# Router and shared expert with tokens stationary, and a reordered start of the expert stage, in a two-layer fp32 block

## Chip, cores and metric

The kernel runs on one core of a Trainium2 chip. The metric is device time in microseconds of one launch, the median of the runs shown.

## What is computed

Two layers, each with a token mixing part (three kinds of attention, gated and merged) and a mixture-of-experts part. 256 tokens, model width 1024, 64 experts of width 256, one shared expert of width 256, all in fp32. Cut to what matters here:

```python
u = x * (1 + sc2) + sh2
scores = sigmoid(u @ w_router)                      # 256 x 64
biased = scores + router_bias
# 8 groups of 8 experts: sum of the two best of each, the 4 best groups kept
# of those groups the 8 best experts by biased
w = scores[chosen] / sum(scores[chosen]) * 2.5
routed = sum over chosen e of w_e * (silu(u @ w_gate[e]) * (u @ w_up[e])) @ w_down[e]
shared = (silu(u @ ws_gate) * (u @ ws_up)) @ ws_down
x = layer_norm(ALPHA * x + (1 + g2) * (routed + shared))
```

## The kernel before

The program is written engine by engine, with semaphores set and awaited by hand. The order of each engine's work is the order of its program text, so what stands behind a waiting instruction on its engine waits too. `KD` is 8 (blocks of 128 of the model width), `KF` 2, `NT` 2 (tiles of 128 tokens), `S` 256 tokens, `E` 64, `F` 256. `uT` holds the modulated activations with the model width on partitions; `pb` is the PSUM, eight banks of 512 fp32 columns.

An fp32 matmul is issued as two passes, and each pass has its own load of the stationary block, so a `contract` over 8 blocks is 16 passes.

**Weights.** SP loads everything but the experts into a ring of six units (`load_item`, L380), each item behind the work that used its units before (`used`, L352). The items around the change are the router's weights (one unit, L412), the shared expert's gate and up (two units, L403), its down weights (L407), and then the second norm's rows and the last but one expert (L400, L408), issued after the first two pairs of experts. The experts are loaded in pairs into two slots (`load_pair`, L414), a slot's next pair as soon as TensorE has freed it (`gu_free`, `wd_free`).

**One layer.** Projections, attention, branches, `mix_out` (L664), the first layer norm on VectorE (`norm`, L1271), a transpose of the normed rows (`transpose_x`, L497), and the modulation into `uT`, by half on VectorE (`modulate`, L1127) and ScalarE (`modulate_hi`, L902). From there the changed stretch:

- TensorE, `router` (L677): tokens are stationary (128 x 128 of `uT`), the router's 64 columns move. Then it waits for ScalarE's exponential (`er_ready`, L685).
- TensorE, gate of the shared expert (`gate_or_up`, L687): here the weights are stationary and the 256 tokens move, so the result has the hidden width on partitions.
- VectorE, `route` (L1306): sigmoid's denominator and reciprocal, bias, the two best of each group, the four best groups, the group mask added group by group (L1331), the eight best experts, `chosen`, the gates.
- TensorE, `places` (L700): with triangular and all-ones matrices it counts each token's place in its expert's list, from `chosen`.
- TensorE, up of the shared expert, and beside it VectorE's `crowding` (L1360): the places and a flag that tells whether an expert has over 64 tokens.
- All engines load the flag into a register and branch (L880 to L885). With these inputs the branch is `compact` (L744); `all_tokens` isn't run.
- `compact` on TensorE: 16 transposes of `uT` back to token rows (L746), the second half behind the shared expert's `sh_h`; ScalarE copies them out as a high part (L986), VectorE subtracts to a low part (L1454). Then the shared down product (`shared_down`, L710), the gathers for the first pairs of experts, and 32 steps, each with one pair of experts: gather, turn, scatter, down, up.

In `compact`, the gathers multiply `u_half` (the high and low parts of the token rows) by `choose`, a matrix that VectorE makes from the places.

Of the kernel before, what the change touches and what calls it, by code (L numbers as in the profile page):

```python
# [28 lines left out]
P = 128  # L29
# [5 lines left out]
def build(nc, x, cT, ada_w, adaT_b, ada_b, w_in, ik_gb, w_br_a, w_br_b, w_br_c, w_out, ln_gb,  # L35
# [38 lines left out]
    for l in range(L):  # L74
# [31 lines left out]
    with ExitStack() as ctx:  # L106
# [92 lines left out]
        hT = hbuf[:, 0:KF * S].rearrange("p (k n) -> p k n", k=KF)  # L199

# [13 lines left out]
        UTOK_BANK = (0, 2)  # L214
# [60 lines left out]
        sh_gate_done = sem("sh_gate_done")  # L275
        sh_gu_done = sem("sh_gu_done")
        sh_sig = sem("sh_sig")
        sh_h = sem("sh_h")
# [72 lines left out]
        def _(sp):  # L351
            def used(item):  # L352
# [27 lines left out]
            def load_item(item):  # L380
# [22 lines left out]
                elif kind == "sh_gu":  # L403
                    for m, w in enumerate((ws_gate, ws_up)):
                        sp.dma_start(dst[:, m * UNIT:(m + 1) * UNIT], w[l].rearrange("(p k) c -> p (k c)", k=KD)).then_inc(s, 16)
# [5 lines left out]
                else:  # L411
                    sp.dma_start(dst[:, 0:KD * E], w_router[l].rearrange("(p k) c -> p (k c)", k=KD)).then_inc(s, 16)  # L412
# [81 lines left out]
        def _(pe):  # L494
# [182 lines left out]
            def router(l):  # L677
                wait_item(pe, l, ("router", 0))
                w = ring_ap(l, ("router", 0))[:, 0:KD * E].rearrange("p (k c) -> p k c", k=KD)
                pe.wait_ge(uT_lo, 2 * l + 2)  # L680
                pe.wait_ge(uT_hi, 2 * l + 2)
                for t in range(NT):
                    ins = contract(pb[:, 2, t * E:(t + 1) * E], lambda k: uT[:, k, t * P:(t + 1) * P], lambda k: w[:, k, :], KD)
                ins.then_inc(router_done, 1)
                pe.wait_ge(er_ready, l + 1)  # L685
# [14 lines left out]
            def places(l):  # L700
# [3 lines left out]
                mm(pb[:, 3, 0:E], before[:], sel[:, 0, :], start=True, stop=True)  # L704
                mm(pb[:, 3, E:2 * E], before[:], sel[:, 1, :], start=True, stop=False)
                mm(pb[:, 3, E:2 * E], ones[:], sel[:, 0, :], start=False, stop=True)
# [904 lines left out]
```

## Time and profile before

| | us |
|---|---|
| median of 3 runs (1972.0 to 1972.67) | 1972.04 |
| the profiled execution, its own time | 1974.67 |
| its span in the profile | 1972.9 |
| TensorE matmul busy | 1846.0 (94%) |
| VectorE busy | 770.1 (39%) |
| ScalarE busy | 323.0 (16%) |
| mean granted TensorE clock | 0.926 of full speed |

The profiled execution is 2.6 us above the median, and 1.8 us of it lie outside the span. A clock of 1.00 is TensorE's level of 2.4 GHz, 0.50 its level of 1.2 GHz. Engines in the views: PE is TensorE's matmuls, PEld its loads of stationary blocks, DVE VectorE, ACT ScalarE, SPq the DMA issues of SP. A time at the head of a row is microseconds from the span's start.

### The profile page before, as it was taken

The page shows a single profiled execution, that of the slowest core. Times are in us where ns is not written, and L with a number is a line of the kernel's source. Part 1 is how long each engine was busy: PE and PEld are TensorE (multiplying, and loading weights), DVE is VectorE, ACT ScalarE, POOL GpSimd, SP SyncE. Part 2 cuts the span into 40 slices and gives each one's busy share as a digit, 9 for nine tenths or more (in the row PEclk, how much of TensorE's full clock was granted, in tenths as well). Part 3 has the DMA queues.
Part 4 walks back from the last instruction along what each step waited for, and adds up shares of the span by engine and source line. Part 5 has one row for each costly group of instructions (what it writes and reads, how often), then busy time and mean ns, then how long its engine had stood idle before and what let it go on. Part 6 is the DMA issues. An engine that isn't in the chain of part 4 may idle for free.

```text
span 1972.9 us, 22413 instructions
## 1 busy us (share of the span) xinstructions
PE 1846.0 (94%) x8468; PEld 1121.1 (57%) x8468; DVE 770.1 (39%) x2019; ACT 323.0 (16%) x761; POOL 53.1 (3%) x117
## 2 busy tenths in 40 slices
PE   2999899998999999999979979999889999999994
PEld 2867458875544444454457745788464445444442
DVE  5355233444333333333243423344343333333334
ACT  0010331000111111111111023200011111111110
POOL 0000120000000000000000002100000000000001
PEclk9989659998999999999988975899989999999998
DMA  9534504664799999999633350087279999999990
GB/s 360 181 120 149 192 0 154 228 242 193 289 420 422 422 421 422 422 422 422 273 138 133 128 213 0 28 287 262 96 315 385 421 422 422 422 422 422 422 421 28
DMA packets 122126, 549.47 MB, mean 279 GB/s; under 512 B 5456, under 2 KB 8144, under 8 KB 72144
## 3 DMA queue, kind: packets, MB, share of 16 engines
q1 hardware_dynamic: 96752, 497.90, 62.6%
q10 hardware_dynamic: 24736, 48.63, 6.8%
q0 software_dynamic: 576, 2.10, 0.3%
q8 instruction: 41, 0.67, 0.1%
q14 instruction: 21, 0.17, 0.0%
HBM read 547.56 MB, written 1.05 MB: 278 GB/s over the span
## 4 chain that ended last, share of the span: by engine, by line
PE 92%; DVE 3%; DMA 1%; ACTq 1%; ACT 1%; issue 1%; POOL 0%; SPq 0%; DVEq 0%; POOLq 0%
PE pb L510 38%; PE pb L784 22%; PE pb L820 12%; PE pb L807 6%; PE pb L610 3%; PE pb L632 2%; PE pb L620 2%; PE pb L524 1%; ACTq L966 1%; PE pb L533 1%; PE pb L633 1%; DVE acc L1116 1%; PE pb L795 1%; PE pb L598 1%; PE pb L797 1%
## 5 line engine op out<-in xcount | busy, mean ns | idle before, releaser
L784 PE MATMUL pb<-experts,ring 128*64 128x512 f32 x2016 | 450.4, 593 | 1.8 <-DVE ring L1425 1.8
L510 PE MATMUL pb<-uT,ring 128*128 128x256 f32 (+1 forms) x1664 | 390.1, 392 | 7.3 <-DMA rbias<-in_router_bias 4.9
L510 PEld LDWEIGHTS pb<-uT,ring 128*128 128x128 f32 (+1 forms) x1664 | 324.3, 196 | 59.5 <-issue 8.2
L784 PEld LDWEIGHTS pb<-experts,ring 128*64 128x64 f32 x2016 | 147.7, 137 | 283.2 <-issue 283.2
L820 PE MATMUL pb<-experts,ring 128*64 128x512 f32 x1008 | 233.9, 599 | 0.9 <-ACT ring L891 0.9
L1434 DVE TENSOR_TENSOR ring<-ring,pb 128x256 f32<-128x256 f32 x64 | 27.0, 422 | 373.0 <-ACT ring L1002 373.0
L1451 DVE SCALAR_TENSOR_TENSOR y_half<-pb,gate_of,y_half 128x512 fp32r<-128x512 f32 x128 | 96.1, 751 | 184.9 <-ACT y_half L1012 184.9
L510 PEld LDWEIGHTS pb<-choose,u_half 128*128 128x128 f32 x1024 | 126.1, 190 | 49.6 <-issue 49.6
L820 PEld LDWEIGHTS pb<-experts,ring 128*64 128x64 f32 x1008 | 67.8, 136 | 128.7 <-issue 127.3
L510 PE MATMUL pb<-choose,u_half 128*128 128x256 f32 x1024 | 139.5, 290 | 0.0
L807 PE MATMUL pb<-y_half,unchoose 128*128 128x512 f32 x512 | 134.2, 404 | 0.9 <-DVE y_half L1451 0.9
L1012 ACT ACTIVATE y_half<-pb,gate_of 128x512 fp32r<-128x512 f32 x128 | 87.9, 687 | 277.6 <-PE pb L820 277.6
L1116 DVE SCALAR_TENSOR_TENSOR acc<-experts,silu_c,acc 128x512 f32<-128x512 f32 x140 | 105.0, 750 | 3.5
L807 PEld LDWEIGHTS pb<-y_half,unchoose 128*128 128x128 f32 x512 | 91.4, 189 | 19.8 <-DVE y_half L1451 1.8
L510 PE MATMUL pb<-experts,ring 128*128 128x256 f32 x384 | 93.0, 386 | 0.9 <-ACT experts L891 0.9
L1002 ACT ACTIVATE ring<-pb 128x256 f32<-128x256 f32 x64 | 24.5, 383 | 399.9 <-PE pb L784 399.9
L510 PE MATMUL pb<-ring,uT 128*128 128x64 f32 (+2 forms) x320 | 85.2, 433 | 4.0 <-ACT uT L907 4.0
L510 PEld LDWEIGHTS pb<-experts,ring 128*128 128x128 f32 x384 | 73.3, 192 | 14.5 <-issue 3.8
L891 ACT COPY ring<-pb 128x256 f32<-128x256 f32 (+1 forms) x128 | 61.3, 479 | 119.3 <-PE pb L510 62.2
L1234 DVE SCALAR_TENSOR_TENSOR yacc<-pb,masks 128x384 f32<-128x384 f32 x48 | 26.7, 556 | 117.0 <-PE pb L610 117.0
L610 PE MATMUL pb<-experts 64*128 64x128 f32 (+1 forms) x192 | 70.9, 528 | 1.5 <-ACT experts L891 1.3
L510 PEld LDWEIGHTS pb<-ring,uT 128*128 128x128 f32 x320 | 53.0, 220 | 31.8 <-issue 31.2
(158 smaller groups left out, 1406.0 us busy)
## 6 DMA issues: line engine op xcount, KB each, us to landing
experts<-in_w_gate SPq DMA_DIRECT2D x62, 2048.0 KB, 11.2
experts<-in_w_up SPq DMA_DIRECT2D x62, 2048.0 KB, 15.7
experts<-in_w_down SPq DMA_DIRECT2D x62, 2048.0 KB, 13.4
ring<-in_w_in SPq DMA_DIRECT2D x26, 2048.0 KB, 10.2
experts<-in_ada_w ACTq DMA_DIRECT2D x20, 2048.0 KB, 14.7
ring<-in_ada_w SPq DMA_DIRECT2D x4, 2048.0 KB, 13.8
ring<-in_w_br_a SPq DMA_DIRECT2D x4, 1024.0 KB, 11.1
ring<-in_w_br_b SPq DMA_DIRECT2D x4, 1024.0 KB, 14.2
```

Of the source, the lines that this page charges most:

```text
L510: ins = mm(dst, lhs(k), rhs(k), start=(k == 0), stop=(k == n - 1))
L610: ins = mm(pb[:, SCORE_BANK[i % 3], KOFF[t]:KOFF[t] + KEYS[t]], qT[br][r:r + DH, h // 2, t * P:(t + 1) * P], kT[br][r:r + DH, (h // 2 if b ...
L620: ins = nc.tensor.transpose(pb[:, 2 + i % 2, m * P:(m + 1) * P], lg[:, i % 4, m * P:(m + 1) * P], ident[:])
L632: mm(o, v[:, 0, c:c + DH], pT[:, i % 2, 0:S], start=True, stop=False)
L784: ins = mm(pb[64 * e:64 * e + 64, 2, :], xg[:, k % HALF_K, o:o + CAP], expert(l, slot, e, last)[:, 0:2, k * F:(k + 1) * F], start=(k == 0) ...
L807: ins = mm(pb[:, 4 + 2 * half + t, :], unchoose[:, parity, t * P:(t + 1) * P], y_half[:, part, half * 512:(half + 1) * 512], start=False, ...
L820: ins = mm(pb[64 * e:64 * e + 64, half, :], hgT[:, k, CAP * e:CAP * (e + 1)], expert(l, slot, e, last)[:, 2, k * D + half * 512:k * D + (h ...
L891: return nc.scalar.copy(dst, src)
L1012: nc.scalar.mul(y_half[:, 0, half * 512:(half + 1) * 512], pb[:, half, :], gate_of[:, 0:1])\
L1116: ins = v.scalar_tensor_tensor(a, w[:, k, :], silu_c[:, 1, k:k + 1], a, ALU.mult, ALU.add)
L1434: link(v.tensor_tensor(sig, sig, pb[:, 2, 0:F], ALU.mult))
L1451: v.scalar_tensor_tensor(y_half[:, 1, o], pb[:, half, :], gate_of[:, 0:1], y_half[:, 0, o].bitcast(F32), ALU.mult, ALU.subtract).then_inc( ...
```

## The change

- The router's, the gate's and the up weights are loaded side by side into three units of the ring, 576 columns for each of the 8 blocks: one item, three transfers.
- Tokens are stationary for all of them. One group of products per token tile covers router and gate together (64 + 256 = 320 columns), a second one up (256 columns). Results have tokens on partitions; `places` comes after up. The wait for `er_ready` on TensorE is gone.
- The shared expert's hidden rows are made by VectorE with tokens on partitions (`shared_h`), turned by four transposes on TensorE, and copied by ScalarE to `hT`.
- The 16 token transposes go first, into banks 4 to 7, with ScalarE's copy and VectorE's subtraction of the second token tile ahead of the router's work and of the affine step, and of the first tile behind the shared expert's gate and up.
- Routing: ScalarE gives tanh(x/2) instead of exp(-x), so that one operation on VectorE makes the sigmoid; the group mask is added by one operation for each token tile, with a broadcast operand, in place of 16 for both.

```diff
-        items += [(l, "wout", 0), (l, "ln", 0), (l, "router", 0), (l, "sh_gu", 0), (l, "sh_d", 0),
+        items += [(l, "wout", 0), (l, "ln", 0), (l, "sh_in", 0), (l, "sh_d", 0),
...
-    N_UNITS = {"br": 1, "ln": 1, "router": 1, "sh_d": 1, "scratch": 1, "expert": 3}
-    N_DMAS = {"sh_gu": 2, "ln": 2, "scratch": 0, "expert": 3}
+    N_UNITS = {"br": 1, "ln": 1, "sh_in": 3, "sh_d": 1, "scratch": 1, "expert": 3}
+    N_DMAS = {"sh_in": 3, "ln": 2, "scratch": 0, "expert": 3}
...
-        UTOK_BANK = (0, 2)
+        UTOK_BANK, PLACE_BANK, SHARED_T_BANK = (4, 6), 3, 0
+        SHW = E + 2 * F
...
-                elif kind == "sh_gu":
+                elif kind == "sh_in":
                     sp.wait_ge(sh_gu_done, l + 1)
-                elif kind == "router":
-                    sp.wait_ge(router_done, l + 1)
...
+                elif kind == "sh_in":
+                    to = dst[:, 0:KD * SHW].rearrange("p (k c) -> p k c", k=KD)
+                    for w, c0, c1 in ((w_router, 0, E), (ws_gate, E, E + F), (ws_up, E + F, SHW)):
+                        sp.dma_start(to[:, :, c0:c1], w[l].rearrange("(p k) c -> p k c", k=KD)).then_inc(s, 16)
...
+            def u_tokens(l):
...
                 pe.wait_ge(uT_lo, 2 * l + 2)
                 pe.wait_ge(uT_hi, 2 * l + 2)
+                for t in (1, 0):
+                    for k in range(KD):
+                        o = (k % 4) * P
+                        ins = nc.tensor.transpose(pb[:, UTOK_BANK[t] + k // 4, o:o + P], uT[:, k, t * P:(t + 1) * P], ident[:])
+                    ins.then_inc(utok_done[l], 1)
...
+            def router_and_gate(l):
+                wait_item(pe, l, ("sh_in", 0))
+                w = shared_in(l)
+                for t in range(NT):
+                    ins = contract(pb[:, t, 0:E + F], lambda k: uT[:, k, t * P:(t + 1) * P], lambda k: w[:, k, 0:E + F], KD)
                 ins.then_inc(router_done, 1)
-                pe.wait_ge(er_ready, l + 1)
+
+            def shared_up(l):
+                w = shared_in(l)
+                for t in range(NT):
+                    ins = contract(pb[:, 2 + t, 0:F], lambda k: uT[:, k, t * P:(t + 1) * P], lambda k: w[:, k, E + F:SHW], KD)
+                ins.then_inc(sh_gu_done, 1)
...
             def shared_down(l):
+                pe.wait_ge(sh_tok, l + 1)
+                h = h_rows.rearrange("p (t f) -> p t f", t=NT)
+                for t in range(NT):
+                    for k in range(KF):
+                        ins = nc.tensor.transpose(pb[:, SHARED_T_BANK, k * S + t * P:k * S + (t + 1) * P], h[:, t, k::KF], ident[:])
+                ins.then_inc(sh_turned, 1)
+                pe.wait_ge(utok_ready[l], NT)
                 pe.wait_ge(sh_h, l + 1)
...
             def compact(l):
 
-                for t in (1, 0):
-                    if t == 0:
-                        pe.wait_ge(sh_h, l + 1)
-                    for k in range(KD):
-                        o = (k % 4) * P
-                        ins = nc.tensor.transpose(pb[:, UTOK_BANK[t] + k // 4, o:o + P], uT[:, k, t * P:(t + 1) * P], ident[:])
-                    ins.then_inc(utok_done[l], 1)
                 shared_down(l)
-                pe.wait_ge(utok_ready[l], NT)
...
-                router(l)
-
-                wait_item(pe, l, ("sh_gu", 0))
-                w = ring_ap(l, ("sh_gu", 0)).rearrange("p (q k c) -> p q k c", q=2, k=KD)
-                gate_or_up(0, w[:, 0]).then_inc(sh_gate_done, 1)
+                u_tokens(l)
+                router_and_gate(l)
+                shared_up(l)
                 places(l)
-                gate_or_up(1, w[:, 1]).then_inc(sh_gu_done, 1)
...
+                act.wait_ge(utok_done[l], 1)
+                u_high(1)
                 act.wait_ge(router_done, l + 1)
-                nc.scalar.activation(rt[:, 0, :, :], pb[:, 2, 0:NT * E].rearrange("p (t e) -> p t e", t=NT), ACT.Exp,
-                                     scale=-1.0).then_inc(er_ready, 1)
-                act.wait_ge(sh_gate_done, l + 1)
-                nc.scalar.activation(eh[:], pb[:, 0, :], ACT.Sigmoid).then_inc(sh_sig, 1)
+                nc.scalar.activation(rt[:, 0, :, :], pb[:, 0:NT, 0:E], ACT.Tanh, scale=0.5).then_inc(er_ready, 1)
+                nc.scalar.activation(eh[:].rearrange("p (t f) -> p t f", t=NT), pb[:, 0:NT, E:E + F], ACT.Sigmoid).then_inc(sh_sig, 1)
+                act.wait_ge(sh_gu_done, l + 1)
+                u_high(0)
+                act.wait_ge(sh_turned, l + 1)
+                cp(hT.rearrange("p k n -> p (k n)"), pb[:, SHARED_T_BANK, :]).then_inc(sh_h, 1)
                 act.wait_ge(flag_ready, l + 1)
...
-                sigmoid_den(sc)
+                link(v.tensor_scalar(sc, sc, 0.5, 0.5, ALU.mult, ALU.add))
...
-                for g in range(G):
-                    for t in range(NT):
-                        ins = v.tensor_scalar(gm[:, t, g * G:(g + 1) * G], biased[:, t, g * G:(g + 1) * G],
-                                              gs[:, 2, t, g:g + 1], None, ALU.add)
+                for t in range(NT):
+                    ins = v.tensor_tensor(gm[:, t, :].rearrange("p (g e) -> p g e", g=G),
+                                          biased[:, t, :].rearrange("p (g e) -> p g e", g=G),
+                                          gs[:, 2, t, :].unsqueeze(2).to_broadcast([P, G, E // G]), ALU.add)
...
+            def shared_h(l):
+
+                a = eh[:].rearrange("p (t f) -> p t f", t=NT)
+                dve.wait_ge(sh_sig, l + 1)
+                link(v.tensor_tensor(a, a, pb[:, 0:NT, E:E + F], ALU.mult))
+                dve.wait_ge(sh_gu_done, l + 1)
+                v.tensor_tensor(h_rows.rearrange("p (t f) -> p t f", t=NT), a, pb[:, 2:2 + NT, 0:F], ALU.mult).then_inc(sh_tok, 1)
+                dve.wait_ge(sh_tok, l + 1)
...
                 modulate(2 * l + 1)
+                u_low(l, 1)
                 affine(2 * l)
...
                 crowding(l)
-                dve.wait_ge(sh_sig, l + 1)
-                ffn_h(link, sh_h, sh_gu_done, l + 1)
-                dve.wait_ge(sh_h, l + 1)
+                shared_h(l)
+                u_low(l, 0)
```

## Rows read from the trace of the kernel before

**Rows 1.** The page: the chain that ended last, share of the span by engine.
```profile
PE 92%; DVE 3%; DMA 1%; ACTq 1%; ACT 1%; issue 1%; POOL 0%; SPq 0%; DVEq 0%; POOLq 0%
```
**Rows 2.** Busy times of one expert step: PE, PEld, DVE, ACT, POOL, clock, DMA.
```profile
800.00:814.86 14.86, 14.86 (x80) 7.16 (x78) 5.89 (x20) 2.71 (x5) 0.00 (x0) 1.00 1.01 422
```
**Rows 3.** The chain in order of time, layer 0: start us, us, what.
```profile
479.17 7.08 PE pb L510 x32
...
486.60 9.38 PE pb L510 x32
...
496.82 0.22 PE pb L708 x2
497.04 6.97 PE pb L510 x32
504.01 2.07 issue
506.08 1.97 PE pb L751 x16
508.05 10.78 PE pb L510 x48
```
**Rows 4.** The same chain, layer 1.
```profile
1433.15 7.08 PE pb L510 x32
...
1440.58 8.56 PE pb L510 x32
...
1457.17 2.38 issue
1459.55 2.82 PE pb L751 x16
1462.38 11.62 PE pb L510 x48
```
**Rows 5.** Busy times by stretch, as in rows 2; the clock is third from the end.
```profile
477.40:491.10 13.70, 11.56 (x43) 10.47 (x44) 10.25 (x43) 4.47 (x7) 0.00 (x0) 0.50 1.01 425
...
1429.80:1443.40 13.60, 11.49 (x47) 10.37 (x47) 9.19 (x28) 4.77 (x7) 0.00 (x0) 0.50 1.01 426
...
1460.50:1463.90 3.40, 3.40 (x13) 2.37 (x12) 2.15 (x8) 2.02 (x2) 0.00 (x0) 0.50 1.00 328
```
**Rows 6.** Timeline, VectorE, layer 0: start us, us, engine, line, operation, idle before.
```profile
478.20 4.74 DVE L1300 TENSOR_TENSOR xs<-xs,ring 128x1024 f32<-128x1024 f32 x4
...
486.58 0.23 DVE L1249 TENSOR_SCALAR rt<-rt 128x128 f32<-128x128 f32 x1 [2.97 <-ACT rt L1056]
486.84 0.95 DVE L1250 RECIPROCAL rt<-rt 128x128 f32<-128x128 f32 x1
...
490.68 2.23 DVE L1333 TENSOR_SCALAR rt<-rt,gscore 128x8 f32<-128x8 f32 x16
...
493.85 0.23 DVE L1343 TENSOR_SCALAR rt<-rt 128x128 f32<-128x128 f32 x1
...
497.87 0.15 DVE L1368 TENSOR_SCALAR flag<-gsum 128x1 int32<-128x1 f32 x1
...
504.12 0.69 DVE L1358 TENSOR_TENSOR hbuf<-eh,pb 128x512 f32<-128x512 f32 x1 [5.37 <-PE pb L510]
...
508.26 1.23 DVE L1456 TENSOR_TENSOR u_half<-pb,u_half 128x1024 fp32r<-128x1024 f32 x1 [3.45 <-ACT u_half L891]
```
**Rows 7.** The same timeline, ScalarE: a table load, copies, and the copy of 512 columns.
```profile
479.05 1.28 ACT L1056 ACT_TABLE_LOAD   x1
...
507.21 1.93 ACT L891 CAST u_half<-pb 128x1024 fp32r<-128x1024 f32 x2 [10.60 <-PE pb L751]
...
515.90 0.59 ACT L891 COPY ring<-pb 128x512 f32<-128x512 f32 x1 [6.76 <-PE pb L510]
```
**Rows 8.** The issue of the up weights, by tile: duration ns, start us.
```profile
L405 SPq DMA_DIRECT2D ring<-in_ws_up x1: 431/431/431, 436.6 to 436.6; - x1
```
**Rows 9.** DMA issues of that stretch: KB, us to landing.
```profile
ring<-in_ws_up SPq DMA_DIRECT2D x1, 1024.0 KB, 7.0
```

More of the change, by code:

```diff
@@ L274, in build @@
         er_ready = sem("er_ready")
-        sh_gate_done = sem("sh_gate_done")
         sh_gu_done = sem("sh_gu_done")
         sh_sig = sem("sh_sig")
+        sh_tok = sem("sh_tok")
+        sh_turned = sem("sh_turned")
         sh_h = sem("sh_h")
@@ L703, in places @@
                 pe.wait_ge(chosen, l + 1)
-                mm(pb[:, 3, 0:E], before[:], sel[:, 0, :], start=True, stop=True)
-                mm(pb[:, 3, E:2 * E], before[:], sel[:, 1, :], start=True, stop=False)
-                mm(pb[:, 3, E:2 * E], ones[:], sel[:, 0, :], start=False, stop=True)
-                mm(pb[:, 3, 2 * E:3 * E], ones[:], sel[:, 0, :], start=True, stop=False)
-                mm(pb[:, 3, 2 * E:3 * E], ones[:], sel[:, 1, :], start=False, stop=True).then_inc(placed, 1)
-            def shared_down(l):
+                mm(pb[:, PLACE_BANK, F:F + E], before[:], sel[:, 0, :], start=True, stop=True)
+                mm(pb[:, PLACE_BANK, F + E:F + 2 * E], before[:], sel[:, 1, :], start=True, stop=False)
+                mm(pb[:, PLACE_BANK, F + E:F + 2 * E], ones[:], sel[:, 0, :], start=False, stop=True)
+                mm(pb[:, PLACE_BANK, F + 2 * E:F + 3 * E], ones[:], sel[:, 0, :], start=True, stop=False)
+                mm(pb[:, PLACE_BANK, F + 2 * E:F + 3 * E], ones[:], sel[:, 1, :], start=False, stop=True).then_inc(placed, 1)
+            def shared_down(l):
+                pe.wait_ge(sh_tok, l + 1)
[5 more added lines that the diff above has]
+                pe.wait_ge(utok_ready[l], NT)
                 pe.wait_ge(sh_h, l + 1)
@@ L985, in compact @@
                 _, _, sig, _, hgT, _ = scratch(l)
-                for t in (1, 0):
-                    act.wait_ge(utok_done[l], NT - t)
-                    cp(u_half[:, t, 0].rearrange("p k c -> p (k c)"), pb[:, UTOK_BANK[t]:UTOK_BANK[t] + 2, :].rearrange("p b n -> p (b n)"))\
-                        .then_inc(utok_hi[l], 1)
                 def gathered(four, half, count):
@@ L1245, in normalise @@
                 v.reciprocal(rden[:, i % 4, :], esum[:, i % 4, :]).then_inc(den_ready, 1)
-            def sigmoid_den(a, link=link):
-                link(v.tensor_scalar(a, a, 1.0, None, ALU.add))
-                link(v.reciprocal(a, a))
             def merge(l):
@@ L1350, in route, with ffn_h, u_low @@
                 link(ins)
-            def ffn_h(link, done, up_done=None, value=None):
+            def ffn_h(link, done):
                 a = eh[:]
                 link(v.tensor_tensor(a, a, pb[:, 0, :], ALU.mult))
-                if up_done is not None:
-                    dve.wait_ge(up_done, value)
                 v.tensor_tensor(hT.rearrange("p k n -> p (k n)"), a, pb[:, 1, :], ALU.mult).then_inc(done, 1)
+            def shared_h(l):
[5 more added lines that the diff above has]
+                dve.wait_ge(sh_tok, l + 1)
+            def u_low(l, t):
+                dve.wait_ge(utok_hi[l], NT - t)
+                v.tensor_tensor(u_half[:, t, 1].rearrange("p k c -> p (k c)"),
+                                pb[:, UTOK_BANK[t]:UTOK_BANK[t] + 2, :].rearrange("p b n -> p (b n)"),
+                                u_half[:, t, 0].bitcast(F32).rearrange("p k c -> p (k c)"), ALU.subtract).then_inc(utok_ready[l], 1)
             def crowding(l):
@@ L1452, in step @@
                                                ALU.mult, ALU.subtract).then_inc(y_ready[l], 1)
-                for t in (1, 0):
-                    dve.wait_ge(utok_hi[l], NT - t)
-                    v.tensor_tensor(u_half[:, t, 1].rearrange("p k c -> p (k c)"),
-                                    pb[:, UTOK_BANK[t]:UTOK_BANK[t] + 2, :].rearrange("p b n -> p (b n)"),
-                                    u_half[:, t, 0].bitcast(F32).rearrange("p k c -> p (k c)"), ALU.subtract).then_inc(utok_ready[l], 1)
-                    if t == 1:
-                        choice(0)
+                choice(0)
                 dve.wait_ge(sh_down, l + 1)
```

19 lines of the change are left out of this document (8 added, 11 removed).

## Prediction

> **What bounds the kernel now.** I read the page first: the chain that ended last is 92% TensorE [rows 1]. So the time is the sum of TensorE's stages and of the gaps between them, and an edit counts only where it shortens that string. Next, one step of the expert loop: over 14.86 us TensorE is busy 14.86 us at full clock, and the DMA share is 1.01 [rows 2]. The loop leaves nothing to a change that stands ahead of it, except an earlier start. Its own loads are no fixed timetable either: each is issued when TensorE frees a buffer, so the stream moves with TensorE.
>
> The changed stretch runs, in each layer, from the moment uT is complete to the start of the expert work. In the chain of layer 0 [rows 3] it reads: router 7.08, 0.35 for ScalarE's exponential, gate 9.38, placing 1.06 (to 497.04), up 6.97, a gap of 2.07 in which TensorE loads the flag and branches, 16 token transposes 1.97, then the shared down product from 508.05. From 479.17 to 508.05 that is 28.88 us. Layer 1 [rows 4] has 7.08, 8.56, a gap of 2.38 and transposes of 2.82, and takes 29.23 us (1433.15 to 1462.38).
>
> The third view is the **granted clock** [rows 5]. The wait for the layer norm leaves TensorE idle, and both layers enter the stretch at 0.50, the 1.2 GHz level. It stays there for the whole router and for the first 4.5 us (layer 0) or 2.8 us (layer 1) of the gate, until 491.1 and 1443.4. So 11.9 and 10.2 us of this stretch run at half speed, and half of each (6.0 and 5.1 us) is lost. In layer 1 the clock falls a second time after the 2.38 us gap, from 1460.5 to 1463.9, and costs 1.7; after the 2.07 us gap of layer 0 it does not.
>
> **The change, part by part** (durations from the profiled execution: span 1972.9, its own time 1974.67, 2.6 above the median 1972.04; I work with differences and subtract them from the median).
>
> Router and gate. The router is 32 passes of 64 columns in 7.08 us, 221 ns each at half clock, while a placing pass, also of 64 columns, takes 110 ns at full clock (0.22 for two): such a pass lasts as long as loading its stationary block. A pass of 256 columns takes 218 ns at full clock (up, 6.97 over 32). The change turns 32 + 32 passes into 32 of 320 columns: 218 x 320/256 = 272 ns, 8.7 us at full clock, against 3.5 + 7.0 = 10.5. Saved: 1.8 per layer. The 0.35 between router and gate also goes, as nothing waits there now. Together 2.1.
>
> Transposes first. The 16 cost the same as before (109 ns a start at full clock, 1.75 us, 1.97 with the end of the last). They no longer stand behind the branch, and their split into halves does not either: ScalarE's copies (1.0 each) and VectorE's subtractions (1.23 each [rows 6]) for the second token tile go beside router and gate, which last at least 8.7 us. Queued behind the new VectorE wait for the first ScalarE copy are the affine step, the next turn's preparation and the routing: late by some 5 us (copy done 2.9 us after uT, subtraction 4.2, then 4.74 of affine [rows 6] and under 1 of preparation, done 9.8 in at most), while the routing's input comes some 12 us in. SP's wait for the affine step guards a load that is not issued before up ends. Cost 0. If router and gate ended less than 9.8 us after uT, the routing would pay the rest.
>
> Routing on VectorE. Add and reciprocal (0.23 + 0.95, with gaps 1.21) become one operation of 0.23; 16 operations of 8 columns (2.23) become two of 64 columns with a broadcast operand. No row has one; at the 0.23 that 128 columns take without it, the two are 0.46 at most, and were a broadcast twice as dear, 0.9. I take 0.46, as the columns are half as many. From 486.58 to the chosen experts at 494.08 it was 7.5 us [rows 6]; it becomes 4.8. It starts when router and gate end and is covered by up's 6.97: 5.1 with ScalarE's activation, 1.9 us to spare. Cost 0. The old chain would be 0.9 late, so the shortening is what lets up stand ahead of placing.
>
> ScalarE's tables. In this trace each of the two loads takes 1.28 and runs before the wait for its data [rows 7]; I charge nothing. The Trainium skill, ScalarE: Activation LUTs, "What ACT_TABLE_LOAD costs", puts a switch at about 2.66 us with its drain; by that price, with the load behind the router's end, the chosen experts would be 0.8 late per layer and the total 1.6 worse. This trace shows a load ahead of the wait, so the sum keeps zero.
>
> The tail, where the change **adds** a wait. Before, up's 6.97 hid the way from placing to flag. Now up stands ahead, and after placing TensorE waits: for the flag (0.98 from the last placing pass [rows 3, 6]), for its load and branch (2.07 or 2.38 before, some of which may be draining; at least 1.5 I take, as the shared product, two VectorE operations of 0.69, ends 1.46 after the flag), four transposes with the end of the last 0.6, ScalarE's copy of 512 columns 0.6, semaphores 0.1 [rows 6, 7]. From the end of placing to the down product that is 3.8 to 4.7; I take 4.2, nearer to the rows of 2.07. VectorE's last subtraction ends 3.75 after placing and stays just inside. Before, the same way was 2.07 + 1.97 = 4.04.
>
> At full clock throughout, the stretch would be 1.75 + 8.7 + 6.97 + 1.06 + 4.2 + 0.1 = 22.8 us, against 28.88 - 6.0 = 22.9 now. So **without the clock the change is worth nothing**: what merging saves, the exposed tail takes. The gain is the clock's.
>
> The clock. Before, it rose 2.8 to 4.5 us into the wide matmuls, and the router's narrow ones never raised it. Now the narrow ones are gone. If the transposes do as well as wide matmuls, it rises 2.8 to 4.5 us after uT; if they do nothing, after 3.5 us of transposes at half clock, 6.3 to 8.0. Ends 2.8 and 8.0; I take 5.4, since the transposes of layer 0 at 506.08 stood between gaps and held the full clock, while nothing shows them raising it. Loss 2.7 instead of 6.0 and 5.1.
>
> The second fall. After placing TensorE is now idle for 2.6 to 3.4 us, does four transposes, and is idle again for 0.7: a longer gap than the 2.38 that brought the clock down in layer 1. I charge both layers 1.7, as in that layer [rows 4, 5]. The Trainium skill, TensorE: Matmul & The Clock Gate, "HAM oscillation", warns that waits between bursts of matmuls bring the throttle back each time: it speaks against this change, and by that the trace of layer 1 agrees.
>
> Sum. Layer 0: 28.88 before; after 22.8 + 2.7 + 1.7 = 27.2: 1.7 less. Layer 1: 29.23 + 0.84 (its down product was partly at half clock, 11.62 against 10.78) = 30.07 before, 27.2 after: 2.9 less. Together 4.6: in the profiled execution's terms 1974.67 to 1970.1, and on the median 1972.04 to **1967.4**.
>
> Loads. SP issues three transfers as before and behind the same event; the router's rows arrive now as 1,024 pieces of 256 bytes instead of 128 of 2 KB. The last of the three was issued at 436.6 and landed after 7.0 us [rows 8, 9], over 35 us ahead of use. What small pieces cost is in no row; five times the 7.0 would still be hidden. POOL's queue is untouched.
>
> **The rivals.** 0.2% of this kernel, 3.9 us, is about what a measurement tells from no change.
>
> (a) The clock comes back late: transposes and first wide matmuls count for less, rise after 8.0 us. 1.3 lost per layer: 2.0 faster, 1970.0. For: no row shows transposes raising the clock. Against: they held it at 506.08. Chance 0.22.
>
> (b) **Slower**: after the new gap the half clock does not last 3.4 us but as long as after the layer norm, 13.7 us [rows 5]. That costs 6.85 instead of 1.7 in both layers, 10.3 more: 1977.7. It decides from the point where the half clock behind the gap lasts over 8.0 us. For: the gap is longer than any here. Against: the 13.7 us held 7 us of narrow matmuls, and the dense down product brought layer 1 back at once. Chance 0.06.
>
> (c) The weight stream sets the pace, the share being 1.01, and the earlier start is waited away: 1972.0. Against: TensorE has no gap in a step. Chance 0.06.
>
> (d) No second fall: the load and branch take the short end and the clock holds, as in layer 0 before. 3.4 more: 1964.0. Chance 0.06.
>
> My forecast has 0.60; its own spread from tail (0.5 either way per layer) and clock (1.3) is 1965 to 1969.5. The range takes in (a) and (d): 1964.0 to 1971.5. Faster by over 0.2% (below 1968.1): 0.51 of the forecast's 0.60 and (d), 0.57. Within: 0.09, (a), (c): 0.37. Slower: 0.06.
>
> **What would show it.** In the profile after: 32 router-and-gate passes, most at about 272 ns; clock back to 1.00 some 5 us after the first transpose; placing directly behind up with no gap; then a gap of 2.6 to 3.4 us, and four transposes; half clock for about 3.4 us over the down product; the expert steps unchanged at 14.86. A gap between up and placing would refute the routing's cover, a down product starting over 4.7 us after placing the tail, a half clock of over 8 us at the start of the stretch the clock's share.

## The result and the profile after

The change makes the kernel slower. Its median is 1977.45 us (12 runs, 1974.93 to 1980.6), against 1970.56 for the kernel before (12 runs, 1967.47 to 1973.72): a ratio of 1.0036 [1.0028, 1.0045], 6.9 us more. I had forecast 4.6 less. The profiled execution after has an own time of 1977.23, a span of 1975.4 and a mean clock of 0.927.

The page of after, its span and the busy times:

```profile
span 1975.4 us, 22267 instructions
PE 1837.4 (93%) x8412; PEld 1107.6 (56%) x8412; DVE 764.4 (39%) x1989; ACT 319.3 (16%) x759; POOL 53.1 (3%) x117
```

TensorE is busy 8.6 us less than before, and the span is 2.5 us longer: the loss is idle time. The chain of waits of after, layer 0 (start, length, what; `issue` is time in which the engine waited for nothing that the profile shows):

```profile
476.19 3.65 PE pb L684 x16
479.84 16.29 PE pb L510 x64
496.12 0.17 PE pb L721 x2
...
496.96 0.24 PE pb L725 x2
...
498.01 0.16 DVE flag L1394
...
498.92 0.70 DVE hbuf L1376
499.62 5.56 issue
505.18 1.13 PE pb L732 x4
...
507.03 13.48 PE pb L510 x48
```

and layer 1:

```profile
1433.52 3.62 PE pb L684 x16
1437.14 15.52 PE pb L510 x64
...
1454.55 0.17 DVE flag L1394
...
1456.15 5.41 issue
1461.56 1.13 PE pb L732 x4
...
1463.41 13.15 PE pb L510 x48
```

Much is as forecast: 16 transposes, 64 passes (router, gate and up), placing right behind them. Then come the two rows `issue`, 5.56 and 5.41. VectorE has written the flag at 498.16 and the shared product at 499.62, so everything that the four transposes need exists, and still TensorE starts them only at 505.18: 7.0 us after the flag (6.8 in layer 1). Between placing and the transposes TensorE is idle for 7.98 us, 7.82 in layer 1.

The clock of after (window: length, busy time of PE, PEld, DVE, ACT and POOL with counts, then PEclk, DMA share, GB/s):

```profile
474.43:481.20 6.77, 5.01 (x19) 4.48 (x20) 2.86 (x4) 2.63 (x5) 0.00 (x0) 0.50 1.01 426
481.30:496.90 15.60, 15.60 (x71) 12.48 (x70) 9.71 (x50) 1.51 (x3) 0.00 (x0) 1.00 1.01 422
501.80:511.90 10.10, 6.00 (x10) 2.92 (x11) 0.38 (x3) 0.58 (x1) 0.00 (x0) 0.50 0.88 359
1430.20:1436.90 6.70, 4.96 (x24) 4.58 (x24) 2.25 (x5) 2.94 (x5) 0.00 (x0) 0.50 1.01 428
1457.50:1467.60 10.10, 5.32 (x9) 2.57 (x10) 1.33 (x8) 0.58 (x1) 0.00 (x0) 0.50 0.99 404
800.00:814.86 14.86, 14.86 (x80) 7.16 (x78) 5.56 (x18) 2.72 (x5) 0.00 (x0) 1.00 1.02 423
```

The first half-clock stretch ends 5.1 us after the first transpose in layer 0 and 3.5 us after it in layer 1, where the 16 transposes are still running. The second lasts 10.2 us in both layers. The last row is an expert step, at the 14.86 of [rows 2]: the loop has not changed.

To compare kernels I take, in each profile, the time from TensorE's first operation on the complete uT to the first gather product (514.36 and 1469.50 before, 516.02 and 1472.08 after). It holds everything that the change touches and both falls of the clock.

| | layer 0 | layer 1 | sum | ratio to before, all runs |
|---|---|---|---|---|
| before | 35.2 | 36.4 | 71.5 | 1 |
| after | 39.8 | 38.6 | 78.4 | 1.0036 [1.0028, 1.0045] |

The two stretches explain the whole: 6.9 in the profiles, 6.9 in the medians. The spans differ by only 2.5, since the profiled execution of before lost time elsewhere: it is 4.1 above the median of its 12 runs, its uT of layer 0 is complete 3.0 us later than that of after, and from the first gather to uT of layer 1 it takes 1.3 more, in code that the change leaves as it was.

### The profile page after: what moved, and what is told of

It reads as the page before. It is cut to its first block, busy times and chain, and to the rows that moved or that the text cites. A ratio compares the mean times of both kernels' runs of the same rounds, so it can differ in the third digit from the quotient of the medians.

```text
span 1975.4 us, 22267 instructions
## 1 busy us (share of the span) xinstructions
PE 1837.4 (93%) x8412; PEld 1107.6 (56%) x8412; DVE 764.4 (39%) x1989; ACT 319.3 (16%) x759; POOL 53.1 (3%) x117
## 4 chain that ended last, share of the span: by engine, by line
PE 92%; DVE 3%; DMA 1%; ACTq 1%; issue 1%; ACT 1%; POOL 0%; SPq 0%; DVEq 0%; POOLq 0%
PE pb L510 38%; PE pb L800 22%; PE pb L836 12%; PE pb L823 6%; PE pb L610 3%; PE pb L632 2%; PE pb L620 2%; PE pb L524 1%; PE pb L533 1%; ACTq L979 1%; PE pb L633 1%; DVE acc L1133 1%; PE pb L598 1%; PE pb L811 1%; PE pb L813 1%
## 5 line engine op out<-in xcount | busy, mean ns | idle before, releaser
L510 PE MATMUL pb<-uT,ring 128*128 128x256 f32 (+1 forms) x1536 | 357.1, 389 | 6.6 <-DMA rbias<-in_router_bias 4.9
L510 PEld LDWEIGHTS pb<-uT,ring 128*128 128x128 f32 (+1 forms) x1536 | 295.7, 194 | 55.1 <-issue 8.1
L510 PE MATMUL pb<-ring,uT 128*128 128x512 f32 (+4 forms) x384 | 103.3, 428 | 0.0
L510 PEld LDWEIGHTS pb<-ring,uT 128*128 128x128 f32 x384 | 63.9, 193 | 34.3 <-issue 27.4
L1445 DVE TENSOR_SCALAR ring<-slots,place,gates 128x64 f32<-128x64 f32 x256 | 62.3, 306 | 28.3 <-PE pb L510 28.3
## 6 DMA issues: line engine op xcount, KB each, us to landing
experts<-in_w_gate SPq DMA_DIRECT2D x62, 2048.0 KB, 11.1
ring<-in_w_in SPq DMA_DIRECT2D x26, 2048.0 KB, 10.2
ring<-in_w_br_a SPq DMA_DIRECT2D x4, 1024.0 KB, 11.1
```

The lines of the kernel that those rows point to most:

```text
L510: ins = mm(dst, lhs(k), rhs(k), start=(k == 0), stop=(k == n - 1))
L1445: ins = v.tensor_scalar(weigh[:, t, CAP * e:CAP * (e + 1)], slots[:], column(place, t, e0 + e), column(gates, t, e0 + e), ALU.is_equal, AL ...
```

## The experiments

My theory after reading the trace: the 5.5 us are TensorE's jump over the all-token code, which up's 7 us had hidden. The rivals: the wait for the flag and the register load take them; or the engine is merely idle somewhere else now and the clock does the rest.

### 1 to 3: the branch, the load, the direction of the jump

All three change only TensorE's way from placing to `compact`. The first leaves out, on TensorE, the wait for the flag, the load and the all-token code, the second the branch and the all-token code; the third leaves out nothing, but puts the body that runs directly behind the branch and the other behind it.

```diff
 (1)                                                   (2)
-                pe.wait_ge(flag_ready, l + 1)                          pe.wait_ge(flag_ready, l + 1)
-                crowded = pe.value_load(flag[0:1, 0:1], ...)  ->       pe.value_load(flag[0:1, 0:1], ...)
-                with pe.If(crowded > 0):                      ->       compact(l)
-                    all_tokens(l)
-                with pe.Else():
-                    compact(l)
+                compact(l)
 (3)
-                with pe.If(crowded > 0):
-                    all_tokens(l)
-                with pe.Else():
-                    compact(l)
+                with pe.If(crowded < 1):
+                    compact(l)
+                with pe.Else():
+                    all_tokens(l)
```

> The changed kernel, with TensorE going straight into the compact path: it neither waits for the flag, nor loads it, nor branches (the fallback for over 64 tokens of an expert is left out on TensorE; the other engines keep theirs). In the changed kernel TensorE stands still for 7.98 us (layer 0) and 7.82 us (layer 1) between the last placing pass and the first of the four transposes. Theory J (the cost is TensorE's own load and branch with the instruction fetch behind the jump): what is left is the wait for the shared hidden rows, 2.4 to 2.6 us after placing, and the half clock after the gap is shorter; 11 us from the two gaps and 2 to 4 from the clock, so 1962 to 1966 where the changed kernel has 1977 and the kernel before 1970.6, ratio to before 0.996 to 0.998. Rival W (the wait is for data of another engine, and the branch is quick): the gap stays near 7.9 us and the time near 1977.

> As the first, but TensorE still waits for the flag and loads it into a register, and does not branch on it. If the jump with its fetch is the cost (J): gap 2.5 to 3.2 us after placing, time within 1.5 us of the first kernel. If the load of a register on TensorE is the cost (L): gap 6 to 8 us, time 1974 to 1977. Each carrying half would give a gap of about 5.

> The changed kernel with the two bodies of TensorE's branch exchanged: the compact path stands right behind the branch, the all-token path behind it, nothing left out. J: the branch isn't taken, the code that follows has been fetched in order, and the gap is 2.5 to 3.5 us as in the second kernel; the jump over the all-token path is made at the end of the layer, where TensorE waits for the norm anyway. Time 1962 to 1967, ratio to before 0.996 to 0.998. If any branch on TensorE costs its 7 us, taken or not: gap near 7.9, time near 1977.

Measured: 0.9974 [0.9963, 0.9986], 0.9974 [0.9964, 0.9985] and 0.9974 [0.9962, 0.9986]. All three give back the same 12 us against after. Experiment 2 keeps wait and load and loses nothing, so neither is the cost. Experiment 3 keeps the branch as well and loses nothing, so a branch that falls through costs nothing that shows either (what TensorE waits for last is VectorE's `u_half`). What is left is the **taken jump over the all-token code**. The chain of waits of experiment 3, layer 0:

```profile
475.74 3.65 PE pb L684 x16
479.38 16.29 PE pb L510 x64
...
496.51 0.24 PE pb L725 x2
...
499.19 1.24 DVE u_half L1382
500.43 0.26 issue
500.69 12.71 PE pb L510 x48
```

From the end of placing (496.75) to the down product it is 3.94 us, where I had forecast 4.2; and what comes last is VectorE's subtraction of `u_half`, not the load. The second half-clock stretch is 3.4 us here, as I had taken it (the windows of experiment 3):

```profile
501.40:504.60 3.20, 3.20 (x5) 1.14 (x5) 0.34 (x3) 0.00 (x0) 0.00 (x0) 0.50 1.04 429
1453.70:1456.90 3.20, 3.20 (x5) 1.35 (x4) 0.20 (x2) 0.00 (x0) 0.00 (x0) 0.50 1.03 422
```

### 4: places ahead of up again, in the new kernel

If the jump is hidden behind up again, does the change pay?

```diff
                 router_and_gate(l)
-                shared_up(l)
                 places(l)
+                shared_up(l)
```

(The placing products go into free columns of bank 0, behind one more wait for ScalarE's `sh_sig`.)

> The changed kernel with placing ahead of up again, as it was before (the placing products go to bank 0, columns 320 and on, behind the sigmoid). If the branch takes 7.0 us from the flag, whatever TensorE does meanwhile: TensorE stands still for 5.0 us before placing, up then covers 7 of the 8 us from placing to the resumption, and a gap of 1.0 to 1.6 us is left before the four transposes. Without the clock this is 1.9 us earlier than the changed kernel in each layer; the gap of 5 us can bring the clock down over up and cost 1.7 to 3.5 in each: total 1972 to 1978. If the 7.9 us is made of waits behind placing that need TensorE idle: the gap before the transposes stays over 5 us and the time rises to over 1980.

Measured: 1.0046 [1.0031, 1.0061], no better than after, and a median of 1979.34 where I expected 1972 to 1978. The chain of waits of experiment 4, layer 0, and the window of the half clock:

```profile
494.15 0.66 PE pb L722 x2
...
496.51 9.52 PE pb L510 x32
...
508.45 0.70 PE pb L510
```

```profile
491.30:501.50 10.20, 7.35 (x22) 6.34 (x23) 5.04 (x28) 0.00 (x0) 0.00 (x0) 0.50 0.88 365
```

The jump is hidden now (the transposes start 0.85 us after up), but router and gate had ended at 489.04, and TensorE waits 5.1 us for the routing. The clock falls in that gap, from 491.3 to 501.5, and makes up's 6.97 into 9.52. One gap was exchanged for another; both bring 10.2 us of half clock. So TensorE has to be given work in both places, or the jump must go.

### 5: the same exchange of bodies in the kernel before

```diff
-                with pe.If(crowded > 0):
-                    all_tokens(l)
-                with pe.Else():
-                    compact(l)
+                with pe.If(crowded < 1):
+                    compact(l)
+                with pe.Else():
+                    all_tokens(l)
```

> The kernel before, with only the two bodies of TensorE's branch exchanged, so that the path that runs stands right behind the branch. If the jump's fetch is what the 2.07 and 2.38 us after up were the visible rest of, both gaps close to under 0.4 us, and with them the second fall of the clock in layer 1 (1.7): 5.8 to 6.2 us less than the kernel before, ratio 0.9969. That would be as fast as the changed kernel with the same exchange (1965), and would mean that the changed arrangement is worth about nothing of itself. If the changed arrangement is worth what I forecast (4.6), this kernel stands at 1968 to 1970 and the exchange explains only part.

Measured: 0.9977 [0.9967, 0.9986], some 4.5 us less, where I expected 5.8 to 6.2. The chain of waits of experiment 5, layer 0, where [rows 3] had a gap of 2.07 between up and the transposes:

```profile
496.68 6.97 PE pb L510 x32
503.64 1.94 PE pb L751 x16
```

Gap and second fall of layer 1 are gone. This is the fair comparison of the change: **without the jump, the old order stands at 0.9977 and the new one at 0.9974**, the same within the intervals (the two ran on different chips, each beside its own runs of the kernel before). Experiment 3 is 5.1 us faster than the kernel before, but nearly all of that is the jump's, and the old order gets it too.

### 6 and 7: what in the jump takes the time

Experiment 6 takes the jump as before, over a body of one `shared_down` in place of the all-token code (the rest of that code is left out on TensorE). Experiment 7 keeps the far jump and lets SP issue the next pair's last weights only behind it, so that the DMA engines are quiet while TensorE jumps.

```diff
 (6)
                 with pe.If(crowded > 0):
-                    all_tokens(l)
+                    shared_down(l)
 (7)
+                sp.wait_ge(sh_turned, l + 1)
                 load_pair(l, 1, 2)
```

> The changed kernel with the branch taken as it is, but TensorE's all-token body shrunk to the shared down product (20 instructions; the rest of the fallback is left out on TensorE). It tells the distance of the jump from the jump. If the cost is a fetch of code that lies too far on: gap from placing to the first of the four transposes 2.5 to 3.2 us, time 1963 to 1967. If a taken branch costs it at any distance: gap 7.8, time 1975 to 1979.

> The changed kernel, with the second pair of experts, and the loads behind it, issued only when the four transposes are done, so that no weight transfer runs while TensorE fetches. If the weight stream holds up the instruction transfer: gap 4 to 6 us instead of 7.9. If the fetch takes its time by itself: gap 7.6 to 8.0. The second pair may land late (it is needed some 28 us after issue, and with what follows some 25 are needed), so the total says little; the gap is what counts.

Measured: experiment 6 0.9962 [0.9948, 0.9976], without the long gap (placing ends at 494.73, the down product starts at 498.66: 3.93). So a taken branch shows nothing as such, beside the 3.9 us that VectorE needs anyway; the distance does it. From which distance on was not tried: there are only these two. In after, the DMA view of 502.60 to 503.70, in the middle of the gap, has one packet of another queue than the weights':

```profile
q1 hardware_dynamic: 83, 0.46, 103.1%
q8 instruction: 1, 0.02, 5.5%
```

It is an instruction fetch (42 of them in the run carry 0.69 MB: 16 KB each), starts at 502.67, and TensorE resumes 2.5 us later. Layer 1 has it at 1458.92, the kernel before at 503.54 and 1457.04, each with TensorE resuming 2.5 to 2.6 us later. Experiments 1, 2, 3 and 6 have none in the way from placing to the down product. Experiment 5 has one, at 502.8 and 1453.4, close to the end of up, and TensorE goes on behind up without a gap: a packet alone is no stall; the stall comes with the far jump. The queue carries the fetches of all engines and names none; that the packet is TensorE's rests on these experiments, which change TensorE's code alone. The Trainium skill, Runtime: NRT & Kernel Launch, "Instruction fetch mechanics", says so: a taken branch to a page outside the current window forces a DMA fetch of that page before execution goes on. The trace agrees for the far jump.

Experiment 7 came out at 1.0027 [1.0013, 1.0042]. Its chain of waits, layer 0:

```profile
499.61 0.24 PE pb L726 x2
...
500.66 0.16 DVE flag L1395
...
502.27 3.38 issue
505.65 1.13 PE pb L733 x4
```

The gap from placing to the transposes is 5.8 us instead of 8.0 (5.2 instead of 7.8 in layer 1), and its instruction packet comes 1.9 us after the flag instead of 4.5 (1.7 instead of 4.2 in layer 1):

```profile
DMA packets 1, 0.02 MB, mean 5 GB/s; under 512 B 0, under 2 KB 0, under 8 KB 0
...
q8 instruction: 1, 0.02, 2.6%
```

(window 500.82 to 504.20 of experiment 7; nothing else moves.) So 2.2 to 2.6 us of each gap are the fetch's wait behind the saturated weight stream, and 4.8 and 4.3 us from flag to TensorE's next operation stay without it. In its profile the two stretches are 4.2 us shorter in all than those of after; the ratio, from three runs, has it only 1.8 us faster, with intervals that overlap. The later loads don't explain the difference: the rest of the layers takes 0.7 and 0.1 us more than in after.

### 8 and 12: TensorE kept at work around the routing

Both stand on experiment 3. Experiment 8 splits transposes and up by token tile and puts the halves on either side (placing goes to bank 2; only the order is shown):

```diff
-                u_tokens(l)
+                u_tokens(l, (1,))
                 router_and_gate(l)
-                shared_up(l)
+                u_tokens(l, (0,))
+                shared_up(l, (0,))
                 places(l)
+                shared_up(l, (1,))
```

Experiment 12 puts the 16 transposes behind placing, where TensorE otherwise waits for the flag and the shared product (ScalarE's and VectorE's parts for the second tile move with them, and the waits for uT stay at the head; only the order is shown):

```diff
-                u_tokens(l)
                 router_and_gate(l)
                 shared_up(l)
                 places(l)
+                u_tokens(l)
```

> The changed kernel with the bodies exchanged, and TensorE's order rearranged: transposes of the second tile, router and gate, transposes of the first tile, up for the first tile, placing (in bank 2), up for the second tile. Up of the second tile (3.5 us) covers the flag and part of what follows; the four transposes start 0.8 us after up, and the down product is held by ScalarE's copy and VectorE's subtraction of the first tile, 2.3 us after up. Against the same kernel without the rearrangement: 1.0 to 1.8 us per layer, and 1.7 more where the clock no longer falls: 1959 to 1963. If the tail isn't what costs there any more: no difference, 1965.

> The changed kernel with the bodies exchanged, and the 16 token transposes moved from the head to behind placing, where TensorE waits for the flag. At the head they take 3.65 us at half clock. If they only took the clock's slow time that router and gate would then take, moving them is worth 1.75 less 1.1 for the copies that now end later, plus 1.7 where the filled gap keeps the clock up: 0.7 to 2.4 us per layer, 1960 to 1963.5. If the transposes at the head are what raises the clock early, its rise comes later by up to 3.4 us from uT and the gain shrinks by up to 1.7 per layer: 1962 to 1966.

Measured: 0.9958 [0.9945, 0.9971] and **0.9950 [0.9933, 0.9966]**, the two lowest ratios of all; their intervals overlap. The chain of waits of experiment 12, layer 0, and its windows:

```profile
474.26 18.27 PE pb L510 x64
...
493.38 0.24 PE pb L725 x2
...
497.28 1.14 DVE u_half L1384
...
498.47 1.55 PE pb L510 x3
```

```profile
474.30:479.30 5.00, 5.00 (x10) 3.23 (x11) 4.31 (x8) 0.00 (x0) 0.00 (x0) 0.50 1.01 424
479.50:504.00 24.50, 22.13 (x98) 16.13 (x97) 11.22 (x58) 3.28 (x5) 0.00 (x0) 1.00 1.01 418
```

The clock rises 5.1 us after uT and does not fall again: the idle time after placing is filled with the transposes. The stretch to the first gather takes 30.8 and 30.9 us, 4.9 less in all than in experiment 3, and the ratios say 4.7. In experiment 8 too the clock does not fall again.

### 9, 10 and 11: the parts of the change, one at a time

Experiment 9 puts the short routing chain alone into the kernel before. Experiment 10 puts the old chain back into experiment 3, experiment 11 takes its products of router and gate apart again (64 and 256 columns, tokens still stationary).

```diff
 (9, and reversed in 10)
-                    ... ACT.Exp, scale=-1.0
+                    ... ACT.Tanh, scale=0.5
-                sigmoid_den(sc)
+                link(v.tensor_scalar(sc, sc, 0.5, 0.5, ALU.mult, ALU.add))
-                for g in range(G):
-                    for t in range(NT):
-                        ins = v.tensor_scalar(gm[:, t, g * G:(g + 1) * G], biased[...], gs[:, 2, t, g:g + 1], None, ALU.add)
+                for t in range(NT):
+                    ins = v.tensor_tensor(gm[:, t, :]..., biased[:, t, :]..., gs[:, 2, t, :].unsqueeze(2).to_broadcast([P, G, E // G]), ALU.add)
 (11)
-                for t in range(NT):
-                    ins = contract(pb[:, t, 0:E + F], ..., lambda k: w[:, k, 0:E + F], KD)
+                for c0, c1 in ((0, E), (E, E + F)):
+                    for t in range(NT):
+                        ins = contract(pb[:, t, c0:c1], ..., lambda k: w[:, k, c0:c1], KD)
```

> The kernel before with the shorter routing chain alone (tanh on ScalarE, one operation for the sigmoid, two for the group mask). The chain from the activation to the chosen experts falls from 7.5 to 4.8 us or less. In this kernel the gate's 8.6 to 9.4 us covers it either way, so placing starts where the gate ends and the stretch from uT to the first gather stays at 35.2 and 36.4 us: ratio 0.999 to 1.001. If something else waits for the routing (W): 2 to 5 us less.

> The changed kernel with the bodies exchanged, and the old routing chain put back. By my sum the old chain, 7.5 us and 0.33 of ScalarE, is 0.9 us longer than up (6.97) and placing starts that much late in both layers: 1.6 to 2.0 us more than with the short chain (1965), 1966.5 to 1967. If the chain isn't what placing waits for: 1965. Over 4 us more would mean that the gap ahead of placing brings the clock down too.

> The changed kernel with the bodies exchanged, and router and gate as passes of their own again (64 columns for both tiles, then 256 for both), tokens stationary as in the change. At full clock 32 x 110 ns + 32 x 218 ns against 32 x 272 ns: 1.8 us more in each layer. If the narrow passes also bring back or hold the half clock, as the router did in the kernel before: 3 to 5 us more in each layer. Total 1968.5 for the first, 1971 to 1975 for the second; 1965 if the merging is worth nothing.

Measured: 1.0001 [0.9989, 1.0013], 0.9986 [0.9976, 0.9995] and 1.0003 [0.9989, 1.0017].

Alone, the short chain is worth nothing, because in the old order the gate's matmuls cover it. In the new order it is worth 2.4 us (0.9986 against 0.9974, with intervals that overlap, so the ratios alone don't settle it; the stretches are 3.6 apart). The chain of waits of experiment 10, layer 0, shows where placing is late:

```profile
494.99 0.94 DVE rt L1346 x7
...
496.86 0.24 DVE rt L1356
...
497.14 0.43 PE pb L721 x2
```

Router and gate ended at 489.25, and up would end 6.97 later, at 496.22. Placing starts at 497.14, the 0.9 late that I had worked out, and the second half-clock stretch becomes 6.8 us in layer 0 (3.4 in layer 1, as in experiment 3).

Experiment 11 loses 5.7 us against experiment 3. In layer 0 of its profile the 96 passes take 18.15 us, where the 64 merged ones take 16.29: 1.86, against my 1.8. In layer 1 the half clock lasts longer as well:

```profile
1434.37 3.65 PE pb L684 x16
1438.02 21.66 PE pb L510 x96
```

```profile
1433.20:1446.70 13.50, 12.33 (x53) 11.98 (x54) 6.41 (x7) 2.04 (x4) 0.00 (x0) 0.50 1.01 426
```

Half clock lasts until 1446.8, 12.4 us after the first transpose, through transposes and all 64-column passes. This profiled execution took 1979.34, 8.7 above the median of its kernel, so its layer 1 is a dear case and not the rule. In layer 0 of the same profile, with the same passes, the clock rose 5.1 us after the first transpose, while narrow passes ran; so that narrow passes hold it back is not shown. The ratio has the kernel 0.6 us over before.

The table of the first section for all kernels (us of a profiled execution, sums taken before rounding; the ratios rest on all runs):

| kernel | layer 0 | layer 1 | sum | ratio |
|---|---|---|---|---|
| 1 no branch | 33.3 | 32.3 | 65.5 | 0.9974 |
| 2 load alone | 33.3 | 32.2 | 65.5 | 0.9974 |
| 3 compact first | 33.2 | 33.5 | 66.6 | 0.9974 |
| 4 places before up | 39.0 | 39.3 | 78.3 | 1.0046 |
| 5 before, compact first | 33.1 | 32.4 | 65.5 | 0.9977 |
| 6 short jump | 33.3 | 33.4 | 66.7 | 0.9962 |
| 7 quiet DMA | 37.1 | 37.1 | 74.2 | 1.0027 |
| 8 halves | 31.1 | 31.3 | 62.3 | 0.9958 |
| 9 short chain in before | 35.3 | 34.9 | 70.2 | 1.0001 |
| 10 old chain in 3 | 35.8 | 34.4 | 70.2 | 0.9986 |
| 11 apart in 3 | 36.3 | 39.8 | 76.1 | 1.0003 |
| 12 transposes behind | 30.8 | 30.9 | 61.7 | 0.9950 |

## Why the prediction was wrong

It forecast 4.6 us less and got 6.9 more, outside the range and on the other side. By its own steps:

- **Router and gate merged.** Held: 1.8 forecast, 1.86 by experiment 11. The 0.35 between them is gone.
- **Transposes first, cost 0.** Held. They delay nothing, and in layer 1 the clock rises while they run.
- **Routing chain 4.8 and covered by up.** Held: from the first operation at 489.56 to the chosen experts at 494.19 it is 4.6, and placing follows up without a gap. The two broadcast operations take 0.36, inside my 0.46. The old chain would be 0.9 late, and was (experiment 10). VectorE's timeline of after, the sigmoid, the mask and the chosen experts:

```profile
489.56 0.23 DVE L1322 TENSOR_SCALAR rt<-rt 128x128 f32<-128x128 f32 x1 [3.80 <-ACT rt L1071]
...
492.67 0.36 DVE L1344 TENSOR_TENSOR rt<-rt,gscore 128x64 f32<-128x64 f32 x2
...
493.96 0.23 DVE L1355 TENSOR_SCALAR rt<-rt 128x128 f32<-128x128 f32 x1
```

- **Tables, cost 0.** Held, and for a better reason than mine: no load stands in the stretch at all, where [rows 7] had two per layer. The Trainium skill, ScalarE: Activation LUTs, "Table sets: the hidden batching unit", has tanh in sigmoid's set; the trace agrees, as the tanh of 489.25 and the sigmoid behind it run with no load between them.
- **The tail, 4.2 us. This is the step that failed.** It took TensorE's way through load and branch as "2.07 or 2.38 before", at least 1.5. From the end of placing to the down product it became 9.83 and 9.67 us, 5.6 and 5.5 more, and over the 4.7 that was to refute the term. The 2.07 was only the part that stuck out behind up's 6.97. In [rows 3, 6] the flag is written at 498.02 and TensorE comes out of the branch at 506.08: 8.06 us, 8.37 in layer 1. That was the upper bound (measured in after: 7.0 and 6.8), it stood in the rows, and I did not write it down. I read the gap as the cost of the operation, when it was the cost less its cover, and this change takes the cover away. With the jump gone (experiment 3), the same tail is 3.94, and what sets it is not the chain that I added up but VectorE's last subtraction, which ends 3.7 us after placing; I had it at 3.75, just inside.
- **The clock, back after 5.4 us.** 5.1 and 3.5: 0.2 and 1.0 us better than charged. The ends 2.8 and 8.0 held it.
- **The second fall, 1.7 per layer.** The place was right, the size not: 10.2 us of half clock instead of 3.4. Part of it falls into idle time; busy are 6.00 and 5.32 us of it, of which half is lost, 3.0 and 2.7. It follows from the failed step, as experiment 3 with its short gap has the 3.4 again. The Trainium skill, TensorE: Matmul & The Clock Gate, "HAM oscillation", warns of just such idle gaps, and the trace agrees: I weighed that warning with a gap of 3 us instead of 8.

The sum with the measured sizes: tail +11.1, second fall +2.3, clock -1.2 make 12.2 more than forecast, so 7.6 slower than before; the profiles say 6.9. Some 0.5 per layer is counted twice here, as the four transposes ran at half clock and stand in the tail and in the second fall.

Rival (b) had named the fall in this place and its price, and held the point "over 8.0 us" from which it decides; the half clock did last 10.2. But it too had the gap at 3 us, and its own price (6.85 per layer) is more than the 3.0 and 2.7 measured. Most of the loss is the idle time itself, and no rival had that. "Without the clock the change is worth nothing" was close to the truth once the jump is out: experiments 3 and 5 are equal within the noise, though the clock still rises earlier in the new order. With the jump out, my figures at full clock become 22.5 for the new order (the tail at 3.94) and 20.8 for the old (its gap of 2.07 gone), 1.7 more per layer, and the new order has a second fall of 1.6 per layer that experiment 5 has not. Together that is an estimate of 6.6, about what the earlier clock brings: half of the 12.0 and 10.4 us of half clock in experiment 5, less half of the 5.1 and 5.6 in experiment 3, 5.9. Rival (c) fell: the steps are unchanged at 14.86.

**Still open.** Of the 4.8 and 4.3 us that remain without a weight stream, 2.9 and 2.6 lie between the fetch and TensorE's next operation, and 1.9 and 1.7 between flag and fetch. How these divide into register load, branch, request and refilling was not measured. Nor was how early TensorE takes the branch while it works: in experiment 4 the flag is written at 497.49 and the weight stream has all but ended by 500.8, but the packet comes only at 503.9, 2.1 us before up ends. So with work ahead of the jump the time from the flag is a bound on the jump's cost and not the cost.

## What to carry to other kernels

A gap behind a long operation is the visible rest of what went on underneath: before moving the cover, take as the upper bound the time from the event that the hidden work waits for (here the flag), not the time from the end of the cover. Put the branch body that runs directly behind the branch and the fallback behind it; where a far jump can't be avoided, put some 9 us of work ahead of it (an estimate: up's 6.97 and the 2.07 that stuck out in [rows 3]; the 9.5 us of experiment 4 were enough). A reordering that opens a gap on TensorE pays for it twice, once in idle time and once in the clock, so fill it with work that is free to move, as experiment 12 does with the transposes.

## What the hardware showed that I had not expected

- A far taken jump on TensorE cost 7.0 and 6.8 us from flag to first operation under a saturated weight stream, 4.8 and 4.3 without one (experiment 7), and nothing that shows over a short body (experiment 6) or on the path that falls through (experiment 3).
- The one instruction packet waits for its turn: 4.5 us from flag to fetch with the weight stream at 101% of the DMA engines (after), 1.9 with the queues empty (experiment 7).
- Transposes raise the clock: in layer 1 of after it rose 3.5 us after the first, before any wide product. With router and gate apart (experiment 11) it took 5.1 us in layer 0 and 12.4 in layer 1; what decided between the two is not shown.
- The half clock did not follow the length of the gap alone: 3.4 us behind the 3.9 from placing to the down product in experiment 3, 6.8 behind TensorE's gap of 5.8 in experiment 7, and 10.2 behind gaps of 5.1 (experiment 4) and 8.0 (after).
